# Sub-layer boundaries in token halves: last square, ones-matmuls, norm factor and first feature tile; tiles 0 and 1 from products made ahead; no dummy matmuls

### What does this kernel compute?

```python
def rms_norm(x, g):
    xf = x.astype(jnp.float32)
    y = xf * lax.rsqrt(jnp.mean(xf * xf, axis=-1, keepdims=True) + RMS_EPS)
    return (y * g.astype(jnp.float32)).astype(x.dtype)

for i in range(DEPTH):                       # DEPTH = 2
    f = swiglu(rms_norm(h, g[0]), ffn_w_gate[i, 0], ffn_w_up[i, 0], ffn_w_down[i, 0])
    h = h + 0.5 * rms_norm(f, g[1])
    m = rms_norm(h, g[2])
    m = stick_breaking_mixer(m, ...) if i == 0 else swa_sink_mixer(m, ...)
    h = h + rms_norm(m, g[3])
    f = swiglu(rms_norm(h, g[4]), ffn_w_gate[i, 1], ffn_w_up[i, 1], ffn_w_down[i, 1])
    h = h + 0.5 * rms_norm(f, g[5])
return h[:, N_META:]
```

### What was edited?

At each of the five boundaries the 272 tokens (256 behind the sliding-window sub-layer) are cut into two halves. The square of output tile 7, the ones-matmuls, Ln, Exp and the first tile's `y_hi` are made for one half and then for the other; the halves' sums go to two PSUM banks. ScalarE scales tiles 0 and 1 of the old residual by the next pre-norm's gains ahead of the boundary (`xg`), and VectorE makes `y_hi` and `y_lo` of these two tiles as `f*gg*factor + xg`, with `gg` the product of the post and pre gains, before `xT` itself is renewed; `xT` is renewed in the order 2, 3, 4, 0, 5, 1, 6, 7. TensorE multiplies tile 0's high part in two token halves, then tile 1's high part, then both low parts, then tiles 2 to 7 as before. ScalarE squares tiles 4 and 5 singly. The four dummy matmuls are gone.

```diff
+def token_halves(t):
+    mid = (t.t_out + L) // 2
+    return (t.t_out, mid), (mid, L)
+
+X_ORDER = [2, 3, 4, 0, 5, 1, 6, 7]
+
+def bank_half(t):
+    return (2, 3) if t.kind == "swa" else (bank_out(t)[2], bank_out(t)[1])
...
+        xg = [pre_ms, pre_ln]
+        fg = [sq[:, 4, :], sq[:, 5, :]]
...
# ScalarE, ahead of the output panels
+                if t.u < 5:
+                    for d in range(2):
+                        nc.scalar.activation(xg[d][:], xT[:, d, :], ACT.Copy,
+                                             scale=gains[:, SUBS[t.u + 1].pre + d:SUBS[t.u + 1].pre + d + 1])\
+                            .then_inc(xg_ready, 1)
...
# ScalarE, at the boundary
-                for d in range(6, 8):
-                    a.wait_ge(f_done, KT * k + d + 1)
-                    nc.scalar.activation(sq[:, d, t0:L], out_tile(ps, t, d), ACT.Square).then_inc(f_sq, 1)
-                save_f(2)
-
-                a.wait_ge(post_sum, k + 1)
-                nc.scalar.activation(post_ln[:, t0:L], ps[:, bank_post(t), t0:L], ACT.Ln,
-                                     scale=t.factor ** -2 / D).then_inc(post_log, 1)
-                a.wait_ge(post_log, k + 1)
-                nc.scalar.activation(post_f[:, t0:L], post_ln[:, t0:L], ACT.Exp, scale=-0.5).then_inc(post_ready, 1)
+                for d in range(4, 7):
+                    a.wait_ge(f_done, KT * k + (6 if t.kind == "swa" and d == 4 else d + 1))
+                    nc.scalar.activation(sq[:, d, t0:L], out_tile(ps, t, d), ACT.Square).then_inc(f_sq, 1)
+                    if d == 5:
+                        save_f(2)
+                a.wait_ge(f_done, KT * k + KT)
+                for c0, c1 in token_halves(t):
+                    nc.scalar.activation(sq[:, 7, c0:c1], out_tile(ps, t, 7)[:, c0 - t0:c1 - t0],
+                                         ACT.Square).then_inc(f_sq, 1)
+
+                for i, (c0, c1) in enumerate(token_halves(t)):
+                    a.wait_ge(post_sum, 2 * k + i + 1)
+                    nc.scalar.activation(post_ln[:, c0:c1], ps[:, bank_half(t)[i], c0:c1], ACT.Ln,
+                                         scale=t.factor ** -2 / D).then_inc(post_log, 1)
+                    a.wait_ge(post_log, 2 * k + i + 1)
+                    nc.scalar.activation(post_f[:, c0:c1], post_ln[:, c0:c1], ACT.Exp, scale=-0.5).then_inc(post_ready, 1)
...
# VectorE
+                for i, (c0, c1) in enumerate(token_halves(t)):
+                    v.wait_ge(post_ready, 2 * k + i + 1)
+                    nc.vector.scalar_tensor_tensor(out=fg[0][:, c0:c1], in0=fT[:, 0, c0:c1], scalar=gg[:, 2 * k:2 * k + 1],
+                                                   in1=post_f[:, c0:c1], op0=ALU.mult, op1=ALU.mult).then_inc(first_t, 1)
+                    v.wait_ge(first_t, 2 * k + i + 1)
+                    c0 = max(c0, tn)
+                    add = nc.vector.tensor_tensor(y_hi[:, 0, c0:c1], fg[0][:, c0:c1], xg[0][:, c0:c1], ALU.add)
+                    add.then_inc(yh_ready if i else first_half, 1)
+                nc.vector.scalar_tensor_tensor(out=fg[1][:, t0:L], in0=fT[:, 1, t0:L], scalar=gg[:, 2 * k + 1:2 * k + 2],
+                                               in1=post_f[:, t0:L], op0=ALU.mult, op1=ALU.mult).then_inc(part_ready, 1)
+                v.wait_ge(part_ready, k + 1)
+                nc.vector.tensor_tensor(y_hi[:, 1, tn:L], fg[1][:, tn:L], xg[1][:, tn:L], ALU.add).then_inc(yh_ready, 1)
+                for d in range(2):
+                    nc.vector.tensor_tensor(fg[d][:, tn:L], fg[d][:, tn:L], xg[d][:, tn:L], ALU.add).then_inc(first_y, 1)
+                    v.wait_ge(first_y, 2 * k + d + 1)
+                    v.wait_ge(yh_ready, KT * b + d + 1)
+                    nc.vector.tensor_tensor(y_lo[:, d, tn:L], fg[d][:, tn:L], y_hi[:, d, tn:L].bitcast(F32),
+                                            ALU.subtract).then_inc(yl_ready, 1)
...
-                for d in range(KT):
-                    if d > 0:
-                        u_of(d + 1)
+                for i, d in enumerate(X_ORDER):
+                    u_of(i + 1)
...
# TensorE, start of the next sub-layer
+                def first_hi(k, a, b, opens):
+                    for i in range(head):
+                        g, c0 = t.g0 + i, max(a, first_col(t, i))
+                        if k == 0:
+                            pe.wait_ge(lo_ready, 2 * g + 1)
+                        for c in range(2):
+                            dst = ps[:, BANK_IN[i][c], c0:b]
+                            pc = slice(256 * k + P * c, 256 * k + P * c + P)
+                            nc.tensor.matmul(dst, w_lo[:, g % SLOTS, pc], y_hi[:, k, c0:b], start=opens, stop=False,
+                                             skip_group_check=True)
+                            nc.tensor.matmul(dst, w_hi[:, g % SLOTS, pc], y_hi[:, k, c0:b], start=False, stop=False,
+                                             skip_group_check=True)
...
+                if t.u:
+                    (a0, a1), (b0, b1) = token_halves(SUBS[t.u - 1])
+                    pe.wait_ge(post_log, 2 * t.u)
+                    pe.wait_ge(first_half, t.u)
+                    first_hi(0, a0, a1, True)
+                    pe.wait_ge(yh_ready, KT * t.u + 1)
+                    first_hi(0, b0, b1, False)
+                    pe.wait_ge(yh_ready, KT * t.u + 2)
+                    first_hi(1, a0, b1, False)
+                    first_lo(0)
+                    first_lo(1)
+                for k in range(2 if t.u else 0, KT):
...
# TensorE, end of a sub-layer
-                    for d in (6, 7, 0):
...
-                    if t.u < 5:
-                        for _ in range(IDLE):
-                            nc.tensor.matmul(ps[:, 3 if t.kind == "swa" else bank_out(t)[3], t0:L], cst("ones"), sq[:, 0, t0:L],
-                                             start=True, stop=True)
+                    for i, (c0, c1) in enumerate(token_halves(t)):
+                        bank = bank_half(t)[i]
+                        pe.wait_ge(f_sq, 7 * t.u + 5)
+                        mm = nc.tensor.matmul(ps[:, bank, c0:c1], cst("ones"), sq[:, 6, c0:c1], start=True, stop=False)
+                        if i == 0:
+                            mm.then_inc(panel_done, 1)
+                        pe.wait_ge(f_acc, 4 * t.u + 4)
+                        nc.tensor.matmul(ps[:, bank, c0:c1], cst("ones"), sq[:, 0, c0:c1], start=False, stop=False)
+                        pe.wait_ge(f_sq, 7 * t.u + 6 + i)
+                        nc.tensor.matmul(ps[:, bank, c0:c1], cst("ones"), sq[:, 7, c0:c1],
+                                         start=False, stop=True).then_inc(post_sum, 1)
```

More of the change, by code:

```diff
@@ L141, in bank_out @@
     return [0, 1, 2, 3, 4, 5, 6, 7] if t.kind == "sb" else [4, 5, 6, 7, 0, 1, 2, 3]
-def bank_post(t):
-    return bank_out(t)[2]
 def out_tile(ps, t, d):
@@ L172 @@
 HEAD = 3
-IDLE = 4
 TOK_BANK, X_BANK = 4, 0
@@ L209, in build @@
         post_f = sb("post_f", [P, L])
+        gg = sb("gg", [P, 16])
         with ExitStack() as over:
@@ L305, in build @@
         x_ready = sem("x_ready")
+        gg_ready = sem("gg_ready")
+        xg_ready = sem("xg_ready")
+        part_ready = sem("part_ready")
+        first_t = sem("first_t")
+        first_half = sem("first_half")
+        first_y = sem("first_y")
         yh_ready = sem("yh_ready")
@@ L472, in split_y @@
                 t0 = SUBS[b].t_in
-                for d in range(KT if b == 0 else 1, KT):
-                    a.wait_ge(x_ready, KT * (b - 1) + d + 1)
+                for d in range(KT if b == 0 else 2, KT):
+                    a.wait_ge(x_ready, KT * (b - 1) + X_ORDER.index(d) + 1)
                     nc.scalar.activation(y_hi[:, d, t0:L], xT[:, d, t0:L], ACT.Copy,
@@ L664, in save_f @@
                     nc.scalar.copy(fT[:, 2 * n:2 * n + 2, t0:L], out_pair(ps, t, n)).then_inc(f_saved, 1)
-                for n in range(3):
+                for n in range(2):
                     a.wait_ge(f_done, KT * k + 2 * n + 2)
@@ L669, in _ @@
                         .then_inc(f_sq, 1)
-                    if n < 2:
-                        save_f(n)
-                for d in range(6, 8):
-                    a.wait_ge(f_done, KT * k + d + 1)
+                    save_f(n)
+                for d in range(4, 7):
+                    a.wait_ge(f_done, KT * k + (6 if t.kind == "swa" and d == 4 else d + 1))
                     nc.scalar.activation(sq[:, d, t0:L], out_tile(ps, t, d), ACT.Square).then_inc(f_sq, 1)
-                save_f(2)
-                a.wait_ge(post_sum, k + 1)
-                nc.scalar.activation(post_ln[:, t0:L], ps[:, bank_post(t), t0:L], ACT.Ln,
-                                     scale=t.factor ** -2 / D).then_inc(post_log, 1)
-                a.wait_ge(post_log, k + 1)
-                nc.scalar.activation(post_f[:, t0:L], post_ln[:, t0:L], ACT.Exp, scale=-0.5).then_inc(post_ready, 1)
+                    if d == 5:
[10 more added lines that the diff above has]
```

(75 more changed lines are left out.)

### What did one profiled run look like?

The page is one execution under the profiler, slowest core; times in us unless marked ns, Lnnn a source line. Parts: engine busy times, 40 slices in busy tenths (PEclk is TensorE's granted clock), DMA queues, the critical chain, the costliest instruction groups (busy, mean ns, idle before and its releaser), DMA issues.

```text
span 1054.8 us, 20040 instructions
## 1 busy us (share of the span) xinstructions
PE 1042.6 (99%) x8114; PEld 1007.8 (96%) x8114; DVE 629.9 (60%) x864; ACT 508.1 (48%) x712; POOL 10.9 (1%) x21
## 2 busy tenths in 40 slices
PE   9999999999999999999999999999999999999997
PEld 8999999999899999999999999999998899999886
DVE  6665553467565766555437755554489777755533
ACT  5554343446454555434335644343446755544433
POOL 0000000000000000000000000000011000000000
PEclk9999999999999999999999999999999999999999
DMA  8564554513332446445442564454513244655441
GB/s 280 201 239 159 174 185 162 184 53 121 121 120 81 160 159 225 176 162 184 173 167 73 212 224 161 167 192 160 183 57 121 81 160 164 237 197 176 182 180 40
DMA packets 25829, 170.15 MB, mean 161 GB/s; under 512 B 3120, under 2 KB 3888, under 8 KB 5808
## 3 DMA queue, kind: packets, MB, share of 16 engines
q1 hardware_dynamic: 24624, 167.26, 44.7%
q10 hardware_dynamic: 1152, 2.11, 0.6%
HBM read 168.31 MB, written 1.05 MB: 161 GB/s over the span
## 4 chain that ended last, share of the span: by engine, by line
PE 95%; DVE 1%; DMA 1%; ACT 1%; issue 0%; SPq 0%; DVEq 0%; ACTq 0%
PE ps L1059 25%; PE ps L1060 25%; PE ps L1061 25%; PE ps L1095 3%; PE ps L1104 3%; PE ps L1097 3%; PE ps L1395 2%; PE ps L1396 2%; PE ps L1394 2%; PE ps L1197 1%; DMA raw<-in_panels_dram 1%; PE ps L1216 1%; PE ps L1462 1%; PE ps L1328 1%; PE ps L1301 1%; PE ps L1164 1%
## 5 line engine op out<-in xcount | busy, mean ns | idle before, releaser
L462 ACT CAST w_hi<-raw 128x1024 fp32r<-128x1024 f32 x310 | 310.8, 1048 | 395.1 <-PE ps L1061 303.0
L693 DVE TENSOR_TENSOR w_lo<-raw,w_hi 128x1024 fp32r<-128x1024 f32 x310 | 367.9, 1225 | 188.6 <-ACT w_hi L462 188.1
L1059 PE MATMUL ps<-y_hi,w_lo 128*128 128x272 f32 (+1 forms) x1458 | 421.7, 289 | 0.8 <-DVE pre_ms L722 0.6
L1061 PE MATMUL ps<-y_lo,w_hi 128*128 128x272 f32 (+1 forms) x1458 | 418.9, 287 | 0.0
L1060 PE MATMUL ps<-y_hi,w_hi 128*128 128x272 f32 (+1 forms) x1458 | 417.4, 286 | 0.0
L1059 PEld LDWEIGHTS ps<-y_hi,w_lo 128*128 128x128 f32 x1458 | 274.7, 188 | 2.7 <-issue 1.9
L1060 PEld LDWEIGHTS ps<-y_hi,w_hi 128*128 128x128 f32 x1458 | 274.6, 188 | 0.2
L1061 PEld LDWEIGHTS ps<-y_lo,w_hi 128*128 128x128 f32 x1458 | 274.7, 188 | 0.0
L1060 PE MATMUL ps<-h_hi,w_hi 128*128 (+1 forms) x528 | 152.5, 289 | 0.0
L1061 PE MATMUL ps<-h_lo,w_hi 128*128 (+1 forms) x528 | 151.9, 288 | 0.0
L1059 PE MATMUL ps<-h_hi,w_lo 128*128 (+1 forms) x528 | 151.5, 287 | 0.0
(11 more groups left out here) (143 smaller groups left out, 1002.2 us busy)
## 6 DMA issues: line engine op xcount, KB each, us to landing
raw<-in_panels_dram SPq DMA_DIRECT2D x155, 1024.0 KB, 4.8
raw<-in_panels_dram SPq DMA_DIRECT2D x6, 256.0 KB, 8.2
sq<-in_panels_dram SPq DMA_DIRECT2D x1, 1024.0 KB, 9.4
out_dram<-fT SPq DMA_DIRECT2D x4, 256.0 KB, 2.0
const<-in_const_dram ACTq DMA_DIRECT2D x1, 920.0 KB, 5.5
xT<-in_x_dram ACTq DMA_DIRECT2D x3, 272.0 KB, 7.3
raw<-in_panels_dram SPq DMA_DIRECT2D x4, 128.0 KB, 3.7
gain_row<-in_row_dram SPq DMA_DIRECT2D x1, 512.0 KB, 5.5
```

The source lines that it names most:

```text
L462: nc.scalar.copy(w_hi[:, g % SLOTS, part], raw_part(g, part)).then_inc(hi_ready, 1)
L693: nc.vector.tensor_tensor(w_lo[:, g % SLOTS, part], raw_part(g, part), w_hi[:, g % SLOTS, part].bitcast(F32), ALU.subtract).then_inc(lo_re ...
L1059: nc.tensor.matmul(dst, w_lo[:, slot, pc], yh, start=first, stop=False, skip_group_check=shared)
L1061: return nc.tensor.matmul(dst, w_hi[:, slot, pc], yl, start=False, stop=last, skip_group_check=shared)
```

### How fast was the old version?

| | |
|---|---|
| time, median of 3 runs | 1056.77 us (1056.71 to 1056.96) |
| the profiled execution's own time | 1056.58 us |
| its span in the trace | 1054.8 us |
| PE busy | 1042.6 us, 99% |
| DVE busy | 629.9 us, 60% |
| ACT busy | 508.1 us, 48% |
| granted TensorE clock, mean of the span | 0.999 |

### What happened to the run time?

About level: a run takes 0.30% more time than it did.

| | before | after |
|---|---|---|
| time, median | 1056.68 us (1056.00 to 1057.05, 8 runs) | 1060.11 us (1058.37 to 1062.26, 8 runs) |
| ratio to before | 1 | 1.0030, 95% interval 1.0020 to 1.0039 |
| the profiled execution: time, span | 1056.58, 1054.8 us | 1058.56, 1056.6 us |
| mean granted clock of the timed runs | 0.998 to 1.000 (18 later runs) | 0.995 to 1.000 |

What follows compares the result with a forecast made beforehand. TensorE, busy 99% of the span, was taken to bound the kernel; five boundaries keeping 0.45 to 1.3 us each, less about 1 us, gave 1.5 to 5.5, likeliest 4.3 us less: 1052.5 us, range 1050 to 1070.

Steps and rivals of the forecast that it cites:

- The forecast's sum for one boundary: At each of five boundaries: earlier first product less the narrow products' cost, keeping 1.3 us at 0.07 us each, 0.45 at 0.117.
- a first product 1.75 us sooner: At each boundary, halved work lets TensorE's first product start some 1.75 us earlier; not all of it is kept.
- what 24 narrow products cost over 12 wide ones: TensorE at each boundary: 12 products split into 24 narrow ones, each put at 0.07 or 0.117 us; wide ones 0.125 us.
- its bracket: Price of one narrow product on TensorE: 0.07 us keeps 1.3 us a boundary, 0.117 us keeps 0.45.
- the path from the last square to it: At a boundary, last square through ones-matmuls, Ln, Exp and VectorE operations to first product: 3.99 us before, about 2.2 after.
- idle work beside the path: At the boundaries, the four dummies lie beside the path to the first product, so taking them out frees nothing.
- The loss inside the attention: About 1 us taken off the five boundaries' gain, where the normed heads must drain before the next tiles.
- a rival that did not come true: Narrow products run like f32 passes, 0.24 us each; five boundaries lose 2.5 us each, 1069 us; chance of slower 0.40.

### Why was the prediction wrong?

The forecast was 4.3 us faster, 1052.5 us with a range of 1050 to 1070; the change measured 1060.11 against 1056.68 us, 3.4 us slower.

**The main cause: half-width products cost nearly full price.** The change multiplies the first feature tile behind a boundary (tile 0) in two token halves, so that TensorE can begin when the first half is normed. A product of 136 columns takes 0.112 us, one of 272 columns 0.126 us, so halving tile 0 turns 1.5 us of work into 2.7. Put alone into the kernel before, the halves made it 1062.43 against 1056.25 us, 1.15 us a boundary. At the changed kernel's first boundary they buy a first product 0.76 us sooner (2.92 instead of 3.68 us behind the last product of the sub-layer ahead) and lose it and 0.4 us more by the time the third feature tile (tile 2) is due (8.71 against 8.27 us). With tile 0 at full width and all else as changed, the kernel took 1057.56 us: some 2.5 of the 3.4 us are gone.

Not all of these 2.5 us is shown to be the price of the products. In the traces full width starts tile 2 between 0.41 and 0.46 us sooner at the first four boundaries, 1.7 us together, and 0.7 us of that is waited away inside the attention (2.4 instead of 1.7 us of waits). The timed runs' mean clock rose too, from 0.995 to 1.000 with the halves to 0.998 to 1.000 without them. How the 2.5 us divide between price and clock stays open.

It is not the few columns above 128: products of 128 columns behind the sliding-window sub-layer take 0.112 us too. The Trainium skill ("TensorE: Matmul & The Clock Gate", section "LDWEIGHTS (loading the stationary operand)") gives a weight load in ns as about its columns divided by 1.2, which makes an estimate of 107 ns for 128 columns. At full clock the 0.112 us agree with that as a floor, since each of these products loads new weights; at half clock the trace of the kernel with ScalarE's copy moved back has such products 0.22 us apart, twice that. The trace's own duration of one load, at full clock, is 0.19 us, and it overlaps the load ahead. That the load is the limit was not tried.

**The step that failed.** The forecast's sum for one boundary was a first product 1.75 us sooner, less what 24 narrow products cost over 12 wide ones; at 0.07 us for a narrow product 1.3 us were kept, at 0.117 us 0.45. Five such boundaries, less about 1 us, gave 4.3 us less, a sum from the cheap side of the middle, although no row it had showed a product of these rounded operands narrower than 256 columns, and those start about 0.12 us apart. The price came out near the dear end of its bracket. But at the dear end too the forecast was a gain; what failed is the balance of a boundary, used five times. At the three boundaries behind feed-forward sub-layers the first product came 1.40 us sooner and not 1.75, as the path from the last square to it took 2.60 us (first boundary) and not 2.2, a sum with next to nothing in it for hand-offs; there 0.26 to 0.29 us were kept. Behind the two attention sub-layers it came only 0.70 and 0.41 us sooner, and tile 2 started 0.42 and 0.76 us later than before. The five together lose 0.36 us.

Behind the first attention it is VectorE's sum of squares that sets the time, which comes late behind the last weight panel whatever is halved: with ScalarE's copy of two output tiles moved out of the way the first product stayed 3.61 us behind the last one, and the kernel at 1059.92 us. Behind the second, ScalarE's two scaled tiles made ahead (`xg`), new with the change, stand between its last weight cast and its first square: they begin 0.83 us ahead of it, the square starts 2.41 instead of 3.16 us ahead of the sub-layer's last product, and TensorE waits 0.8 us for ScalarE's squares. No run moved them.

With the 1.7 us of waits inside the attention (told below), the measured terms add up to 2.1 us slower (an estimate), near the 2.0 us between the two traced executions (1058.56 against 1056.58 us). The medians lie 3.4 us apart; no trace of a median run shows the other 1.4 us.

**The dummies were called idle work beside the path.** That these four matmuls, whose result nobody reads, don't lie on the path was right, and that leaving them out frees nothing. That it costs nothing, for which the sum had no term, was wrong: the kernel before without its dummies, and with nothing else changed, took 1060.96 against 1056.59 us. TensorE, busy 1.84 of 4.20 us at a boundary, then ran at half its clock (1.2 GHz) for 3.4 us, 1.5 us lost each time, at two of the five boundaries in the traced execution. What share of the changed kernel's 3.4 us this is stays open. Its own trace shows no such stretch ahead of the span's end, at 1058.56 us. But its time goes with the clock: four timed runs with a mean clock of 0.998 or more took 1058.37 to 1060.12 us, four with 0.995 to 0.997 took 1060.11 to 1062.26 us, and 18 timed runs of the kernel before have none under 0.998. With ScalarE's copy moved back the trace has one such stretch, at a boundary with the same narrow products and no dummies, and tile 2 there comes 1.5 us later. One such stretch in the median run would be the missing 1.4 us; that is an estimate, and not shown. With half-width dummies back no run fell under 0.998, but a late weight panel in the traced run spoilt the comparison (1062.68 us).

**The loss inside the attention was seen, and put at about 1 us.** It was more: TensorE waits 0.9 us in the first attention and 0.8 us in the second, for results of VectorE that its table of waits did not list before. The timelines of VectorE and of TensorE's sum of squares over partitions show how, before and then after the change, first attention:

```profile
224.24 2.52 DVE L716 TENSOR_TENSOR fT<-fT 128x1088 f32<-128x1088 f32 x3 [1.50 <-ACT fT L481]
226.80 2.36 DVE L693 TENSOR_TENSOR w_lo<-raw,w_hi 128x1024 fp32r<-128x1024 f32 x2
230.50 0.44 DVE L722 TENSOR_SCALAR pre_ms<-ps 128x272 f32<-128x272 f32 x1 [1.34 <-PE ps L1077]
...
229.84 0.62 PE L1077 MATMUL ps<-fT,const 128*128 128x272 f32 x2
```

```profile
226.41 2.53 DVE L743 TENSOR_TENSOR fT<-fT 128x1088 f32<-128x1088 f32 x3 [1.50 <-ACT fT L498]
228.97 2.36 DVE L720 TENSOR_TENSOR w_lo<-raw,w_hi 128x1024 fp32r<-128x1024 f32 x2
231.25 0.43 DVE L749 TENSOR_SCALAR pre_ms<-ps 128x272 f32<-128x272 f32 x1
...
229.85 0.62 PE L1155 MATMUL ps<-fT,const 128*128 128x272 f32 x2
```

VectorE's additions of squares for the pre-norm start 2.17 us later, 0.27 us of it because the whole boundary lies later, the rest since tiles 0 and 1 now cost VectorE more operations. TensorE's sum, which `pre_ms` (the mean square for the pre-norm) reads, starts at the same time as before (229.85 against 229.84 us), but the 1.34 us that VectorE used to wait for it are eaten up: `pre_ms` comes 0.75 us later, behind VectorE's last `w_lo`, and what waits for the pre-norm factor comes later with it. With tile 0 at full width and dummies back (1057.35 against 1056.25 us, no stretch at half clock ahead of the end) the kernel still does not beat the one before: the 0.7 us gained at each of the three boundaries behind a feed-forward sub-layer is lost again in 2.4 us of waits inside the attention and 0.6 us at the last boundary. No run takes VectorE's added work out, so this cause is read from the traces and not tested.

**What held.** The range held the time, but by luck: its upper end stood there for a rival that did not come true. That rival, narrow products at the rate of unsplit float32 (0.24 us for 136 columns), had the direction right and the cause wrong: they cost 0.112 us.

### What carries over to other kernels?

Before halving matmuls to start sooner, price one half product from start to start, with its weight load: where it costs 0.112 against 0.126 us, halving pays only if the earlier start is worth more than the doubled count. Work without a reader can hold the clock through a stretch in which TensorE would sit idle (here leaving it out cost 4.4 us); look at the granted clock before taking it out. A gain at a boundary has to be followed to the next wait: slack of 1.34 us on VectorE was gone when its work came 2.17 us later.

### What did the runs show of the hardware?

In the kernel before without its dummies the granted clock fell to 0.50 behind a stretch of 4.2 us in which TensorE was busy 1.84 us, at two boundaries of an execution and not at the three others with much the same work. In the changed kernel with ScalarE's copy moved back it fell once while TensorE was 2.2 us into its narrow products, behind a stretch of 2.8 us in which it was busy 1.94 us. Each fall ahead of the span's end lasted 3.4 us. Products of 128 and of 136 columns, each with new weights, start 0.112 us apart at full clock; those of 136 columns start 0.22 us apart at half clock.
